# Every other megabyte of the feed-forward weights issued from ScalarE's queue instead of SyncE's

## The chip, the cores and the metric

The kernel runs as one program on all 8 cores of one Trainium2 chip. Each core loads all weights from HBM for itself and computes 64 of the 512 tokens. Nothing is exchanged between cores. The metric is the device time of the slowest core in microseconds (us). TensorE is called PE here, VectorE DVE, ScalarE ACT and SyncE SP.

## The reference

One layer of a diffusion backbone, in float32, with 512 tokens of width 2048 and 256 context tokens:

```python
mod = silu(c) @ w_ada + b_ada                      # six vectors of 2048
u = modulate(rms_norm(x, norm1_g), sh1, sc1)
mix, _, _ = _mixer(u, ...)                         # w_in, recurrence, pooling, Fourier, gates, w_out
x = x + g1 * mix
v = modulate(rms_norm(x, norm2_g), sh2, sc2)
gate, up = split(v @ w_ffn_in, 2)                  # 2048 x 11264
x = x + g2 * ((silu(gate) * up) @ w_ffn_out)       # 5632 x 2048
return rms_norm(x, norm_f_g)
```

## The kernel before

**The stream.** All weights arrive as one list of entries, `ORDER`, 356 long: 319 of 1 MB (128 partitions x 2048 float32) and 36 of 256 KB, and `LAST`, a megabyte that is sent in three pieces. SP issues one DMA for each entry in that order (L562 to L587). An entry lands in a slot. There are 16 slots of a megabyte in the second half of the kernel: seven of the ring `w_raw`, and nine named `late_raw` that take over memory which earlier stages have left. `SLOT` gives each entry its slot and the entries that must have been used before. SP waits for these on `panel_used`, which PE raises once for each entry.

**The feed-forward part.** It begins at the entry that is called 0 here and has 132 entries, 0 to 131. Entries 0 to 87 are 22 panels of 4 (`ff_gate` 0, `ff_up` 0, `ff_gate` 1, ...), and entries 88 to 131 are the 4 panels `down`, of 11. From entry 1 on the planner's slots are a plain rotation: entry e takes the slot of entry e - 16.

**Steps.** Every engine runs over the same list `STEPS`, one step for each entry and three more. At the step of entry e, PE waits until e has landed (`has_landed`) and does 4 float32 matmuls with it (L643; a trace shows each as two). Behind a panel whose last entry is s come these: at step s + 1, ACT copies the bank out (`evacuate`, L851) and PE, after entry s + 1, turns the copy (`turn`, L699, 8 instructions). At step s + 2, ACT takes silu (a gate panel, L885) or DVE multiplies (an up panel, L1123) or adds the residual (a down panel, L1085), in which case PE also adds up squares one step later (L727). PE's two banks alternate: the first entry of panel p waits until panel p - 2 is evacuated. ACT does nothing else in this part.

**The end.** `last_panel` takes the three pieces of `LAST` (L657, L660), and behind it stands a fixed chain: turn (L693), squares (L746), root (L965), reciprocal (L1289), result (L1293), store.

Of the kernel before, what the change touches and what calls it, by code (L numbers as in the profile page):

```python
# [50 lines left out]
ENTRY = 2048  # L51
# [58 lines left out]
PANEL_AT = {(what, j): p for p, (what, j, _) in enumerate(PANELS)}  # L110
# [6 lines left out]
def width(entry):  # L117

    if entry[0] == "wide" or (entry[0] == "panel" and PANELS[entry[1]][0] == "pool"):
        return SMALL  # L120
    return ENTRY


def stream_order():


    vec = [("ada_v", a, t) for a in ADA_V for t in range(KT)]
    wide = [("wide", GROUPS + h, q) for h in range(HEADS) for q in range(4)]
    mixer = entries_of(MIXER)
    mixed = [{"v": vec, "w": wide}.get(kind, mixer).pop(0) for kind in MIX]  # L130
    assert not vec and not wide and not mixer
    return entries_of(ADA) + mixed + entries_of(TAIL + OUT + FFN + DOWN)
# [10 lines left out]
ORDER = stream_order()  # L143
LAST = ("panel", PANEL_AT["down", 3], HT // KC - 1)
PIECES = (0, 2, 3, 4)


WIDE_BEFORE, PANEL_BEFORE, VEC_BEFORE = {}, {}, {}
# [8 lines left out]
def slots():  # L157

    short = [n for n, e in enumerate(ORDER) if width(e) == SMALL]

    left = ([("wide", GROUPS + HEADS - 1, 3)] * LATE_INPUT + [("panel", PANEL_AT["out", 0], 0)] * LATE_LRU
            + [("ada_v", G2, KT - 1)] * LATE_VECTOR)
    last = [-1] * (RING * ENTRY // SMALL)
    for e in left:
        last += [ORDER.index(e)] * (ENTRY // SMALL)
    count, placed = {}, {}
    for n, e in enumerate(ORDER):
        w = width(e)  # L170
        if w == SMALL:
            choice = [((RING - 1) * ENTRY + i * SMALL, w) for i in range(ENTRY // SMALL)]
        elif n <= short[-1]:
            choice = [(i * ENTRY, w) for i in range(RING - (n > short[0]))]
        else:
            choice = [(i * ENTRY, w) for i in range(RING + LATE) if last[i * ENTRY // SMALL] < n]
        blocks = {c: range(c[0] // SMALL, (c[0] + w) // SMALL) for c in choice}
        slot = min(choice, key=lambda c: max(last[b] for b in blocks[c]))
        count[slot] = count.get(slot, 0) + 1
        placed[e] = (slot, count[slot], [ORDER[i] for i in sorted({last[b] for b in blocks[slot]}) if i >= 0])  # L180
        for b in blocks[slot]:
            last[b] = n
    return placed


SLOT = slots()
# [196 lines left out]
def build(nc, stream, small, gate_weights, x_all_in, x_own_in, prm_in, c_row_in, const_in, out):  # L383
    with ExitStack() as stack:
# [121 lines left out]
        def sem(name):  # L506
            return stack.enter_context(nc.semaphore(name))

        landed = {slot: sem(f"landed_{slot[0]}_{slot[1]}") for slot in sorted({slot for slot, _, _ in SLOT.values()})}
# [7 lines left out]
        panel_used, ada_v_done, normed = sem("panel_used"), sem("ada_v_done"), sem("normed")  # L517
# [17 lines left out]
        sq_f_done, sum_f_done, root_f, result_ready = sem("sq_f_done"), sem("sum_f_done"), sem("root_f"), sem("result_ready")  # L535
        piece_landed = [sem(f"piece_landed{i}") for i in range(len(PIECES) - 1)]
        last_columns, last_x2, last_squared = sem("last_columns"), sem("last_x2"), sem("last_squared")
# [5 lines left out]
        def raw(entry, first, n):  # L543

            here = SLOT[entry][0][0]
            if here < RING * ENTRY:
                return w_raw[:, here + first:here + first + n]
            return late[here // ENTRY - RING][:, first:first + n]
# [8 lines left out]
        @block.sync  # L557
        def _(sp):
            sp.dma_start(prm[:, :], prm_in).then_inc(prm_landed, 16)
            sp.dma_start(c_row[0:1, :], c_row_in).then_inc(c_row_landed, 16)  # L560
            nbig = nsmall = 0
            for n, entry in enumerate(ORDER):  # L562
                if n in X_STEPS:
                    q = X_STEPS[n]
                    sp.dma_start(x_all[:, 4 * q:4 * q + 4, :], x_all_in[:, 4 * q:4 * q + 4, :]).then_inc(x_landed[q], 16)
                if n == 2:
                    sp.dma_start(const[:, :], const_in[:, 0:C_COUNT]).then_inc(const_landed, 16)
                    sp.dma_start(counts_flat[0:1, :], const_in[0:1, C_COUNT:NCONST]).then_inc(counts_landed, 16)
                    sp.dma_start(own_first[0:1, :], x_own_in[0:1, 0, 0:1]).then_inc(own_landed, 16)
                slot, _, before = SLOT[entry]  # L570
                for last in before:

                    if last[0] == "panel":
                        sp.wait_ge(panel_used, PANEL_BEFORE[last] + 1)
                    elif last[0] == "ada_v":
                        sp.wait_ge(ada_v_done, VEC_BEFORE[last] + 1)
                    else:
                        sp.wait_ge(wide_used, WIDE_BEFORE[last] + 1)
                if width(entry) == SMALL:
                    sp.dma_start(raw(entry, 0, SMALL), small[nsmall]).then_inc(landed[slot], 16)  # L580
                    nsmall += 1
                elif entry == LAST:
                    for i, (a, z) in enumerate(zip(PIECES, PIECES[1:])):
                        sp.dma_start(raw(entry, a * PW, (z - a) * PW), stream[nbig][:, a * PW:z * PW]).then_inc(piece_landed[i], 16)
                else:
                    sp.dma_start(raw(entry, 0, ENTRY), stream[nbig]).then_inc(landed[slot], 16)  # L586
                    nbig += 1  # L587
            for n in (0, 2):
                part = slice(PT * n, PT * n + PT)
                sp.wait_ge(result_ready, n + 1)  # L590
                sp.dma_start(out[:, part, :], result[:, part, :]).then_inc(out_stored[0], 16)
            sp.wait_ge(out_stored[0], 32)
            sp.wait_ge(out_stored[1], 32)
            sp.wait_ge(own_landed, 16)

        @block.tensor
        def _(pe):
# [48 lines left out]
            def last_panel(entry):  # L646

                _, p, c = entry
                pe.wait_ge(columns_used, PANEL_AT["ff_up", D_FF // PW - 1] + 1)
                for piece, (a, z) in enumerate(zip(PIECES, PIECES[1:])):  # L650
                    pe.wait_ge(piece_landed[piece], 16)
# [176 lines left out]
        def _(act):  # L828
# [148 lines left out]
            def squares_of(ks):  # L977

                for k in ks:
                    act.wait_ge(x_landed[k // 4], 16)  # L980
                    if k >= SQUARES:
                        act.wait_ge(squares_added, k - SQUARES + 1)
                    act.activation(squares[:, k % SQUARES, :], x_all[:, k, :], ACT.Square).then_inc(squared, 1)

            def own_squares():

                act.wait_ge(own_copied, 4)
                act.activation(sq_own[:, :, :], x_own[:, :, :], ACT.Square).then_inc(own_squared, 1)

            def token_sums_out():  # L990

                act.wait_ge(sums_ready, 1)
                act.activation(token_sums[:, :], bank[:, 3, 0:2 * OWN], ACT.Copy).then_inc(sums_out, 1)
                act.wait_ge(counts_spread, 1)
                act.activation(counts_flat[:, :], bank[:, 7, 0:GROUPS * GRID_W], ACT.Copy).then_inc(counts_out, 1)
# [8 lines left out]
            def root1_of():  # L1004

                act.wait_ge(summed, 1)
                for b, a, z in ((4, 0, T), (5, T, TALL), (6, TALL, TALL + OWN)):
                    ins = act.activation(rstd[:, a:z], bank[:, b, 0:z - a], ACT.Sqrt, bias=eps_t[:, :], scale=1.0 / D)
                ins.then_inc(root1, 1)
# [13 lines left out]
            def input_high(q):  # L1023
# [6 lines left out]
                for k in range(4 * q, 4 * q + 4):  # L1030
# [5 lines left out]
                        act.wait_ge(u_affine_odd, k // 2 + 1)  # L1036
                    act.activation(u_hi[:, k, :], x_all[:, k, :], ACT.Copy).then_inc(u_hi_done, 1)

            for s, (entry, _, tasks, _) in enumerate(STEPS):
                if s in SQUARE_STEPS:  # L1040
                    squares_of(SQUARE_STEPS[s])
                if s == SUM_STEP:
                    own_squares()
                    token_sums_out()
                    root1_of()
                    c_row_of()
                if s in NORM_AT:
                    x_turned_of(NORM_AT.index(s))
                if entry and entry[:2] == ("wide", GROUPS):
                    input_high(entry[2])  # L1050
                if entry and entry[0] == "wide":
                    high(entry)
                for t in tasks:
                    task(*t)
# [406 lines left out]
```

## Time and profile before

| | |
|---|---|
| time, 3 runs | 1075.45 us median (1075.32 to 1080.01) |
| time of the profiled execution | 1075.1 us |
| its span, core 0, the slowest | 1073.3 us |
| spans of the other cores | 1064.8 to 1072.0 us |
| PE, DVE, ACT busy | 849.3, 379.1, 296.7 us (79%, 35%, 28%) |
| moved by the 16 DMA engines | 355.14 MB, mean 331 GB/s |
| packets of SP's queue | 97.0% of the 16 engines' span |

All times of rows are those of core 0 unless said otherwise. A queue's share is the time its packets took over 16 engines and the span. In a row of instructions, "x8" is the number of records. "us to landing" of a DMA runs from its issue to the last of its semaphore increments. The TensorE clock is given as a share of its full 2.4 GHz.

### The profile page before, as it was taken

To read this page: it belongs to the slowest core of one execution; us is meant where nothing else is said; L and a number is where in the kernel's file an instruction comes from. 1 tells how busy PE (TensorE), PEld (TensorE's weight loads), DVE (VectorE), ACT (ScalarE), POOL (GpSimd) and SP (SyncE) were. 2 spreads that over 40 slices of the span, in tenths; PEclk is the share of its full clock that TensorE was granted. 3 is DMA by queue.
4 is the path that set the end of the run, shared out by engine and by line. 5 is a ranking of instruction groups with operands and counts; after the bars stand their busy time and mean duration, and the time that the engine had idled before them with its cause. 6 is when DMAs were issued, how large, how long until landed. Compare 5 with 4: busy or idle time off the path is not lost.

```text
span 1073.3 us, 9718 instructions; the slowest of 8 cores (1064.8 to 1073.3 us)
## 1 busy us (share of the span) xinstructions
PE 849.3 (79%) x3778; PEld 405.2 (38%) x3778; DVE 379.1 (35%) x565; ACT 296.7 (28%) x468; POOL 0.2 (0%) x4
## 2 busy tenths in 40 slices
PE   2699978986897887896975788999877776767676
PEld 0245524663663545464521334333222222212222
DVE  2642267676996776866613111100000000000001
ACT  2431136255446555562644101100000000000000
POOL 0000000000000000000000000000000000000000
PEclk9689989998898998898998897788789999999999
DMA  9999999999999999999999999999999999999994
GB/s 291 335 309 331 340 341 333 341 339 330 327 342 336 331 338 336 304 329 341 335 343 343 341 332 345 339 333 339 347 336 342 339 340 336 340 343 335 339 338 176
DMA packets 54194, 355.14 MB, mean 331 GB/s; under 512 B 6020, under 2 KB 6661, under 8 KB 12805
## 3 DMA queue, kind: packets, MB, share of 16 engines
q1 hardware_dynamic: 52710, 352.17, 97.0%
q10 hardware_dynamic: 1440, 2.36, 0.7%
q8 instruction: 31, 0.51, 0.2%
q14 instruction: 13, 0.11, 0.0%
HBM read 353.98 MB, written 0.52 MB: 330 GB/s over the span
## 4 chain that ended last, share of the span: by engine, by line
DMA 56%; PE 27%; DVE 10%; issue 3%; ACT 2%; SPq 1%; DVEq 0%; ACTq 0%
DMA late_raw<-in_stream 28%; DMA w_raw<-in_stream 24%; PE bank L643 16%; DMA w_raw<-in_small 5%; DVE w_raw L1076 4%; PE bank L699 3%; PE bank L789 1%; PE bank L678 1%; DVE xcv_even L1173 1%; PE bank L681 1%; PE bank L679 1%; PE bank L777 1%; DVE w_lo L1068 1%; DVE lb L1184 1%; SPq L586 1%
## 5 line engine op out<-in xcount | busy, mean ns | idle before, releaser
L1076 DVE SCALAR_TENSOR_TENSOR w_raw<-w_raw,c_row 128x2048 f32<-128x2048 f32 x64 | 145.5, 2287 | 70.1 <-DMA w_raw<-in_stream 69.9
L851 ACT ACTIVATE turned<-bank 128x512 f32<-128x512 f32 x66 | 39.3, 597 | 461.6 <-PE bank L643 390.1
L678 PE MATMUL bank<-u_hi,w_hi 128*128 128x512 f32 (+1 forms) x256 | 97.4, 380 | 44.9 <-DVE w_lo L1068 19.8
L643 PE MATMUL bank<-late_raw,v_f 128*64 128x512 f32 x392 | 105.8, 671 | 31.1 <-DMA late_raw<-in_stream 20.0
L643 PE MATMUL bank<-w_raw,own_u 128*64 128x512 f32 x424 | 105.7, 631 | 21.2 <-DMA w_raw<-in_stream 12.7
L643 PE MATMUL bank<-w_raw,v_f 128*64 128x512 f32 x312 | 82.5, 657 | 19.6 <-DMA w_raw<-in_stream 9.0
L1123 DVE TENSOR_TENSOR hid<-silu_f,bank 128x256 f32<-128x256 f32 x11 | 4.6, 421 | 256.1 <-PE bank L699 256.1
L643 PE MATMUL bank<-w_raw,c_cols 128*64 128x512 f32 x256 | 72.3, 701 | 27.8 <-DMA w_raw<-in_stream 27.8
L679 PE MATMUL bank<-u_lo,w_hi 128*128 128x512 f32 (+1 forms) x256 | 88.0, 363 | 0.0
L699 PEld LDWEIGHTS bank<-const,turned 128*128 128x128 f32 x512 | 65.8, 201 | 52.8 <-issue 52.4
L678 PEld LDWEIGHTS bank<-u_hi,w_hi 128*128 128x128 f32 x256 | 53.5, 209 | 73.1 <-DVE w_lo L1068 28.1
L699 PE MATMUL bank<-const,turned 128*128 128x64 f32 x512 | 73.7, 290 | 1.5 <-issue 1.5
L681 PE MATMUL bank<-u_hi,w_lo 128*128 128x512 f32 (+1 forms) x256 | 71.0, 361 | 0.0
L643 PEld LDWEIGHTS bank<-late_raw,v_f 128*64 128x64 f32 x392 | 28.2, 148 | 102.0 <-issue 50.6
L643 PE MATMUL bank<-late_raw,hid 128*64 128x512 f32 x192 | 46.5, 604 | 24.7 <-DMA late_raw<-in_stream 20.6
L643 PEld LDWEIGHTS bank<-w_raw,own_u 128*64 128x64 f32 x424 | 28.6, 142 | 77.5 <-issue 54.9
L679 PEld LDWEIGHTS bank<-u_lo,w_hi 128*128 128x128 f32 x256 | 53.4, 209 | 7.0 <-issue 0.2
L838 ACT ACTIVATE w_hi<-w_raw 128x512 fp32r<-128x512 f32 x32 | 20.1, 629 | 126.7 <-DMA w_raw<-in_small 126.5
L643 PE MATMUL bank<-w_raw,hid 128*64 128x512 f32 x152 | 38.3, 629 | 17.1 <-DMA w_raw<-in_stream 15.8
L643 PEld LDWEIGHTS bank<-w_raw,v_f 128*64 128x64 f32 x312 | 22.0, 145 | 65.2 <-issue 37.5
L681 PEld LDWEIGHTS bank<-u_hi,w_lo 128*128 128x128 f32 x256 | 43.4, 208 | 0.0
L643 PEld LDWEIGHTS bank<-w_raw,c_cols 128*64 128x64 f32 x256 | 18.1, 154 | 64.4 <-issue 37.0
(188 smaller groups left out, 807.2 us busy)
## 6 DMA issues: line engine op xcount, KB each, us to landing
w_raw<-in_stream SPq DMA_DIRECT2D x225, 1024.0 KB, 17.1
late_raw<-in_stream SPq DMA_DIRECT2D x94, 1024.0 KB, 33.9
w_raw<-in_small SPq DMA_DIRECT2D x36, 256.0 KB, 14.6
x_all<-in_x_all SPq DMA_DIRECT2D x4, 1536.0 KB, 23.1
gate_w<-in_gate_weights ACTq DMA_DIRECT2D x8, 256.0 KB, 9.0
late_raw<-in_stream SPq DMA_DIRECT2D x1, 512.0 KB, 34.4
late_raw<-in_stream SPq DMA_DIRECT2D x2, 256.0 KB, 25.7
const<-in_const SPq DMA_DIRECT2D x1, 420.0 KB, 20.4
```

The costliest lines, as they stand in the source:

```text
L586: sp.dma_start(raw(entry, 0, ENTRY), stream[nbig]).then_inc(landed[slot], 16)
L643: ins = pe.matmul(bank[half, p % 2, :], rows, raw(entry, i * PW, PW), start=k < 2, stop=k >= last_k - 1)
L678: pe.matmul(bank[:, b, 0:z - a], high, u_hi[:, k, a:z], start=k == 0, stop=False)
L679: pe.matmul(bank[:, b, 0:z - a], high, u_lo[:, k, a:z], start=False, stop=False)
L681: ins = pe.matmul(bank[:, b, 0:z - a], low, u_hi[:, k, a:z], start=False, stop=k == KT - 1)
L699: ins = pe.matmul(cols[:, t, :], turned[:, p % 2, t * P:t * P + P], pair, start=True, stop=True)
L777: ins = pe.transpose(bank[:, 7, t * P:t * P + P], x_all[:, k, t * P:t * P + P], ident[:, :])
L789: ins = pe.matmul(here, x_turned[:, k % 2, t, :], tokens[:, t, :, :], start=t == 0, stop=t == T // P - 1)
L838: act.activation(w_hi[:, u % HI_RING, :], raw(entry, 0, SMALL), ACT.Copy).then_inc(hi_done, 1)
L851: act.activation(turned[:, p % 2, :], bank[:, p % 2, :], ACT.Copy).then_inc(evacuated, 1)
L1068: dve.tensor_tensor(lows(entry, 0, SMALL), raw(entry, 0, SMALL), w_hi[:, u % HI_RING, :].bitcast(F32), ALU.subtract).then_inc(lo_done, 1)
L1076: dve.scalar_tensor_tensor(src, src, 1.0, c_row[:, :], ALU.mult, ALU.mult, accum_out=mod2[:, a - G1, t:t + 1]).then_inc(ada_v_done, 1)
```

## The change

A constant `AHEAD`, 11, and a list `BY_ACT` are added: the entries 17, 19, 21, ... 129 of the feed-forward part, 57 of its 132. SP passes these over; it does not wait for their slots either. ACT issues them, each at the head of the step that lies 11 before the entry's own, behind a wait for the slot's last user. So entry e is issued by ACT at step e - 11, ahead of the evacuation or use that stands in that step. Everything else, the slots, the order of PE's work and the semaphores, stays.

```diff
+AHEAD = 11
+BY_ACT = ORDER[ORDER.index(("panel", PANEL_AT["ff_gate", 2], 1)):ORDER.index(LAST):2]
+BIG_BEFORE = {e: sum(width(o) == ENTRY for o in ORDER[:n]) for n, e in enumerate(ORDER)}
...
             for n, entry in enumerate(ORDER):
...
+                if entry in BY_ACT:
+                    nbig += 1
+                    continue
                 slot, _, before = SLOT[entry]
...
+            def bring(entry):
+                slot, _, before = SLOT[entry]
+                for last in before:
+                    assert last[0] == "panel"
+                    act.wait_ge(panel_used, PANEL_BEFORE[last] + 1)
+                act.dma_start(raw(entry, 0, ENTRY), stream[BIG_BEFORE[entry]]).then_inc(landed[slot], 16)
+
             for s, (entry, _, tasks, _) in enumerate(STEPS):
+                if s + AHEAD < len(ORDER) and ORDER[s + AHEAD] in BY_ACT:
+                    bring(ORDER[s + AHEAD])
```

## Rows read from the trace of the kernel before

**Rows 1.** The page: its 40 slices of DMA share (tenths) and rate.

```profile
DMA  9999999999999999999999999999999999999994
GB/s 291 335 309 331 340 341 333 341 339 330 327 342 336 331 338 336 304 329 341 335 343 343 341 332 345 339 333 339 347 336 342 339 340 336 340 343 335 339 338 176
```

**Rows 2.** Stretches: length, busy (records) of PE, PEld, DVE, ACT, POOL, PEclk, DMA share, GB/s.

```profile
605.00:617.00 12.00, 9.69 (x51) 4.23 (x50) 0.74 (x2) 3.43 (x11) 0.00 (x0) 1.00 1.00 339
629.00:635.00 6.00, 5.64 (x26) 2.71 (x28) 0.26 (x2) 0.60 (x1) 0.00 (x0) 0.84 1.01 335
635.00:641.00 6.00, 6.00 (x26) 2.42 (x26) 1.24 (x5) 0.42 (x1) 0.00 (x0) 0.81 0.99 358
714.00:728.00 14.00, 14.00 (x62) 5.66 (x63) 0.42 (x1) 0.98 (x2) 0.00 (x0) 0.81 0.99 335
850.00:900.00 50.00, 34.94 (x162) 11.98 (x162) 0.84 (x2) 3.15 (x6) 0.00 (x0) 1.00 0.99 339
950.00:1000.00 50.00, 32.99 (x144) 9.78 (x144) 1.28 (x5) 1.61 (x3) 0.00 (x0) 1.00 1.00 338
1050.00:1060.00 10.00, 6.52 (x28) 1.80 (x30) 0.00 (x0) 0.00 (x0) 0.00 (x0) 1.00 0.77 277
```

**Rows 3.** DMA issues between 672 and 1062 us: count, KB each, median us to landing.

```profile
late_raw<-in_stream SPq DMA_DIRECT2D x64, 1024.0 KB, 34.3
w_raw<-in_stream SPq DMA_DIRECT2D x51, 1024.0 KB, 33.2
```

**Rows 4.** SP's instructions of L586: duration ns min/median/max, first and last start.

```profile
L586 SPq DMA_DIRECT2D late_raw<-in_stream x94: 327/2613/8665, 526.2 to 1023.0; - x94
```

**Rows 5.** PE in order of time: start us, us, line, operation, count [idle before].

```profile
672.50 3.56 PE L643 MATMUL bank<-late_raw,v_f 128*64 128x512 f32 x8 [2.07 <-DVE v_f L1218]
685.62 2.33 PE L643 MATMUL bank<-w_raw,v_f 128*64 128x512 f32 x8
694.18 1.29 PE L699 MATMUL bank<-const,turned 128*128 128x64 f32 x8
695.40 6.53 PE L643 MATMUL bank<-late_raw,v_f 128*64 128x512 f32 x24
...
734.63 2.33 PE L643 MATMUL bank<-late_raw,v_f 128*64 128x512 f32 x8
737.12 2.33 PE L643 MATMUL bank<-late_raw,v_f 128*64 128x512 f32 x8 [0.16 <-DMA late_raw<-in_stream]
740.49 2.33 PE L643 MATMUL bank<-late_raw,v_f 128*64 128x512 f32 x8 [1.04 <-DMA late_raw<-in_stream]
```

**Rows 6.** ACT in order of time, at the head of the part.

```profile
682.40 0.60 ACT L851 ACTIVATE turned<-bank 128x512 f32<-128x512 f32 x1 [11.62 <-PE bank L643]
685.72 0.38 ACT L885 ACTIVATE silu_f<-bank 128x256 f32<-128x256 f32 x1 [1.42 <-PE bank L699]
```

**Rows 7.** Waits between 680 and 1060 us: total us, times, longest.

```profile
ACT turned L851 <- PE bank L643: 295.9, 25, 34.1
```

**Rows 8.** ACT's own DMAs: issues (ns min/median/max), landing, share.

```profile
L841 ACTq DMA_DIRECT2D gate_w<-in_gate_weights x8: 334/334/412, 0.7 to 516.4; - x8
DMA to landing us min/median/max: 3.7/9.0/9.7
```

**Rows 9.** The page: issues of the whole kernel beside it.

```profile
w_raw<-in_stream SPq DMA_DIRECT2D x225, 1024.0 KB, 17.1
w_raw<-in_small SPq DMA_DIRECT2D x36, 256.0 KB, 14.6
gate_w<-in_gate_weights ACTq DMA_DIRECT2D x8, 256.0 KB, 9.0
```

**Rows 10.** Stretches around ACT's second and last such DMA (columns of rows 2).

```profile
242.00:247.00 5.00, 3.86 (x20) 2.19 (x17) 2.89 (x4) 4.40 (x8) 0.00 (x0) 1.00 1.00 300
247.00:252.00 5.00, 4.99 (x30) 3.21 (x28) 4.06 (x4) 0.00 (x0) 0.00 (x0) 1.00 0.99 315
252.00:257.00 5.00, 2.99 (x10) 0.78 (x10) 1.75 (x4) 2.38 (x3) 0.00 (x0) 1.00 1.01 360
...
515.00:520.00 5.00, 5.00 (x31) 4.38 (x30) 4.75 (x6) 4.97 (x12) 0.00 (x0) 1.00 0.99 342
520.00:525.00 5.00, 4.84 (x28) 3.93 (x27) 3.50 (x4) 4.53 (x6) 0.00 (x0) 1.00 0.99 356
525.00:530.00 5.00, 5.00 (x29) 2.45 (x29) 1.12 (x1) 2.58 (x4) 0.00 (x0) 1.00 1.01 318
```

**Rows 11.** PE at full clock and at the end, in order of time.

```profile
600.62 3.65 PE L643 MATMUL bank<-late_raw,lru_own 128*64 128x512 f32 x16 [0.75 <-ACT turned L851]
604.21 1.10 PE L699 MATMUL bank<-const,turned 128*128 128x64 f32 x8
...
1043.34 1.10 PE L727 MATMUL bank<-sq,ones 128*128 128x64 f32 x8
...
1061.75 1.94 PE L643 MATMUL bank<-w_raw,hid 128*64 128x512 f32 x8 [0.52 <-DMA w_raw<-in_stream]
1063.51 1.88 PE L657 MATMUL bank<-late_raw,hid 128*64 128x512 f32 x6
```

## The prediction

> **What bounds the kernel now.** I read the page first. The slices show the 16 DMA engines at nine tenths or more from the first to the last but one, at about 340 GB/s [rows 1]. PE is busy 79% of the span, so the next question was which of the two sets the feed-forward part. The stretches answer it: from 850 to 900 and from 950 to 1000 us the DMA share is 0.99 and 1.00 while PE works 34.94 and 32.99 of 50 us [rows 2]. In order of time PE is seen to work without a gap from 672.50 us and to meet its first wait for a DMA at 737.12 [rows 5]. That is entry 25 (six panels of 4 lie before it, and entry 24 starts at 734.63). Entry 130 starts at 1061.75, again on a landing [rows 11]. Between them lie 105 entries and 324.6 us, so the stream delivers one entry in 3.09 us, and entry e lands at about 660 + 3.09 e. PE needs less: a panel from 685.62 to 695.40 is 9.78 us against 12.4 for its 4 entries.
>
> Two more views say how the queue stands. A megabyte of this part lands 33.2 to 34.3 us after its issue [rows 3], which is 10.9 entries of 3.09 us in flight. SP's issue instruction itself takes 2613 ns in the median and up to 8665, where an unhindered one takes 327 [rows 4]: SP's queue is full and pushes back. So the data path is saturated, with eleven megabytes queued behind it. A second queue can shorten the time only if it raises the rate. What it surely does is change the order in which bytes arrive.
>
> **The change part by part.** *Issue cost.* ACT gets 57 issues of 334 ns [rows 8], 19 us in all. They lie in ACT's waits for PE, 295.9 us between 680 and 1060 [rows 7]. SP loses as many. Cost nothing; if that cover were gone, an evacuation would be late by one or two issues, 0.3 to 0.7 us, and PE needs it only two panels on.
>
> *The new waits.* Entry e is issued at step e - 11 and waits for entry e - 16, that is, for PE's entry five steps back. The evacuation that can stand in the same step waits for the entry one step back, which is later. So nothing queued behind the new wait (evacuate, silu, square) becomes late, nor do DVE and PE, which wait for these. ACT runs to its next evacuation as soon as a use is done: in the 4-entry panels it issues two megabytes, 13 and 15 entries ahead of what PE has just done. Cost nothing.
>
> *Bytes.* The same 57 MB and the same packets. What two queues do to the rate is shown only where ACT loads gate weights beside SP's stream. Over the seven stretches in which such a load moves, the first and last of them [rows 10], the rates are 315, 330, 331, 335, 350, 330 and 356 GB/s, mean 335; the fourteen stretches next to them have a mean of 335 too. I take a change of rate of 0. The bounds are 1% either way of the 390 us from 672 to 1062, so 3.9 us down or up, because the rates of neighbouring stretches of 14 and 50 us differ by about that (335 and 339 [rows 2]).
>
> *Order of arrival.* This is the term that counts. ACT's 256 KB land 9.0 us after issue, while SP's 256 KB take 14.6 and its megabytes 17.1 [rows 8, 9]: what comes on ACT's queue does not stand behind what SP has queued, it shares the engines with it. The Trainium skill says this too: each DMA engine round-robins between the queues it has work for (DMA: Bandwidth & Descriptors, Queues, rings and completion order). The 9.0 us agree with it.
>
> Now walk the start. ACT comes to step 6 behind its silu at 685.72 + 0.38 [rows 6], at 686.1 us. By 660 + 3.09 e, entries 0 to 8 have landed and SP has 9 to 16 and two or three even ones queued. ACT issues 17 and 19 into an empty queue. They take half of the engines, 6.2 us an entry, so SP's 9, 10, 11, 12 land near 689.2, 695.4, 701.6 and 707.7 instead of 687.8, 690.9, 694.0 and 697.1. PE, which would want entry 12 at 701.8 (695.40 + 6.53 less an overlap [rows 5]), waits. ACT's 21 and 23 (issued 695.5) land by 711, its 25 and 27 (issued when PE has turned behind entry 12, near 711.7) by 724, its 29 and 31 (near 732) by 745, 33 and 35 after them. PE waits for SP's 13, 14, 15, 16, 18, ... and reaches entry 24 near 750, where the stream before delivered it at 734.2: some 16 us late. These are five entries, namely the odd 25 to 33, that have landed too early. From there both queues need two entries for each panel and get equal shares, so the stock of five odd entries stays, and the DMA engines never run dry (SP keeps about eight even entries queued, as far as the slots reach).
>
> Then the end. The total of bytes by any time is as before, so the last piece lands as before, at 1063.5 at the latest, where L657 starts [rows 11]. But with five odd entries in stock, ACT's queue is empty when PE stands at 120, and SP's 120, 122, ... 130 and 131 land one after the other, 3.09 us apart: counted back from 1063.5, entry 120 at 1045.0. For each, PE has two entries to do. At full clock an entry is 1.80 us (two from 600.62 to 604.21), a turn and a sum of squares 1.10 each [rows 11]. Entries 120 to 130, one turn and one sum make 11 x 1.80 + 2.2 = 22.0 us: PE is through at 1067.0 and not at 1063.5. **Cost 3.5 us.** At a granted clock of 0.81, a mean between its two levels of 1.2 and 2.4 GHz, an entry is 2.14 us (9.78 us less 1.22 for the turn, over 4) and a turn 1.22, so 11 x 2.14 + 2.4 = 26.0 and the cost is 7.5 us. The granted clock has been 1.00 for some 200 us by then, but the rows also show it fall: PE was 81% busy from 605 to 617 at 1.00, and when it worked without a gap from 629 on, the clock was 0.84 and then 0.81 [rows 2]. The end is again a stretch without gaps after one of 70%. With three entries in stock the cost is near 0.5 us (entry 124 lands at 1051.1, seven entries take 12.6), with seven it is 4.5 at full clock. I take 4.5 us: nearer to the full clock, some of it given to the lower one. The bounds are 0.5 and 9 us.
>
> The Trainium skill has a rule on the same clock (TensorE: Matmul & The Clock Gate, Part 1): PE that stays busy is granted the full 2.4 GHz. On core 0 the rows show the reverse from 629 us on. By the rule alone the cost is the full-clock one, 3.5 us.
>
> **The sum.** Issue 0, waits 0, rate 0, order +4.5 us. Span 1073.3 + 4.5 = 1077.8; the profiled execution's own time is 1075.1, so 1079.6; the median of the runs is 0.35 above that: 1080.0 us, 0.4% slower. A measurement of this kernel can tell about 0.5%, 5.4 us, from no change, so "the same" reaches from 1070.1 to 1080.8, and the forecast lies in it.
>
> **The rivals.** *A, the forecast (0.55):* order changes, rate does not. 1076 to 1085, about a third of it over 1080.8.
> *B, the order hardly changes (0.20).* For it: SP's issues are pushed back at about eleven megabytes in flight, and if that limit holds for both queues together, ACT's issue is pushed back too, by 2.6 us a time [rows 4], which its waits hide, and nothing gets far ahead. Against it: ACT's loads overtake SP's [rows 9], though at a time when SP's queue was not full. Time 1075.5, 1074 to 1077. The Trainium skill's rule gives the same: DMAs issued from several engines run on the same 16 DMA engines, and a second issuer saves only issue time (DMA: Bandwidth & Descriptors, Issuing engines are not separate DMA queues). By it alone: 1075.5.
> *C, two queues raise the rate (0.13), the other side.* The mechanism is in the DMA engines: while a packet of one queue is held up, one of the other moves. It decides when it wins more than the 4.5 us of the end and 5.4 on top, 9.9 of 390 us, so from 2.5% on (339 to 347.6 GB/s). For it: single stretches reach 358 and 360 GB/s [rows 2, 10], so the engines can move more than 340 for some microseconds. Against it: 335 and 335 with and without ACT's loads. With 3%: 11.7 us off, 1068.
> *D, a lower rate, or a PE that runs at 0.81 for longer (0.12).* Two places of HBM are read in turn. 1% less is 3.9 us more: 1084; with the end at 0.81 as well, 1087. For it speaks only that nothing excludes it.
>
> **How the numbers follow.** Over 1080.8: a third of A and nearly all of D, 0.18 + 0.11 = 0.29. Under 1070.1: C without its smaller gains, 0.10, and a little for smaller causes, 0.12. The same: 0.59. The range from 1071 to 1085 leaves out most of C and half of D, under 0.2. A's own range is 1076 to 1085.
>
> **What would show it.** In the new profile: (1) 57 issues of L1053 or near it on ACTq, about 334 ns each (B: some of microseconds). (2) The page's rates unchanged at 335 to 343 GB/s (C: 348 and more). (3) ACT's megabytes land much sooner after issue than SP's, some 12 to 20 us against 35 to 50. (4) PE waits for DMA between 700 and 735 us, where it did not wait, and then finds odd entries landed and even ones not: waits at every second entry. (5) From about 1045 us to the end PE has no gaps, and entry 130 starts near 1066 where it was 1061.75. (6) The granted clock of that stretch, 1.00 or 0.81, tells 3.5 from 7.5 us. I would be wrong above all if the rate moved, since 1% of it weighs as much as the whole walk, or if the stock of early entries did not last to the end.

## The result, and the profile after

| | before | after |
|---|---|---|
| time, 16 runs each | 1075.74 us median | 1082.29 us median |
| ratio | | 1.0068, 95% interval 1.0043 to 1.0093 |
| time and span of the profiled execution | 1075.1, 1073.3 us | 1077.58, 1075.7 us (core 1) |
| moved by the DMA engines | 355.14 MB, 331 GB/s | 355.14 MB, 330 GB/s |

The change makes the kernel 0.7% slower, 7.3 us of 1075.7, between 4.6 and 10.0. The medians are of all 16 executions, the ratio is of those in which no die of the chip ran slower than the other, and so it isn't quite the quotient of the medians (1.0061). The time lies in the predicted range (1071 to 1085), and on the side of the forecast (1080.0), but beyond it: the outcome "slower" had 0.29 and "the same" 0.59.

The slices of the page answer to [rows 1]. They show the same rate; only the last slice is emptier, 86 GB/s. It was 176 on core 0 before, and 172 on core 1, whose page this is now:

```profile
DMA  9999999999999999999999999999999999999992
GB/s 291 331 344 337 339 335 336 340 335 336 320 343 334 338 341 332 346 328 343 334 334 347 340 338 338 340 342 337 339 337 340 340 338 338 336 342 335 339 338 86
```

The DMA view from 672 to 1064 us, beside [rows 3], shows the two queues' shares and then their issues with the median us to landing:

```profile
q1 hardware_dynamic: 9834, 69.42, 52.7%
q10 hardware_dynamic: 8208, 59.77, 44.4%
...
late_raw<-in_stream ACTq DMA_DIRECT2D x35, 1024.0 KB, 25.0
w_raw<-in_stream SPq DMA_DIRECT2D x29, 1024.0 KB, 46.9
late_raw<-in_stream SPq DMA_DIRECT2D x28, 1024.0 KB, 47.2
w_raw<-in_stream ACTq DMA_DIRECT2D x22, 1024.0 KB, 23.7
```

A megabyte of ACT lands 24 to 25 us after its issue, one of SP 47 us. Where all took 33 to 34 before, one kind has become early and the other late. ACT's issues, with their durations, answer to [rows 8]; the view of L1053:

```profile
L1053 ACTq DMA_DIRECT2D late_raw<-in_stream x35: 334/512/794, 674.8 to 1012.2; - x35
L1053 ACTq DMA_DIRECT2D w_raw<-in_stream x22: 334/334/443, 674.4 to 1018.3; - x22
```

ACT is not pushed back. PE in order of time on core 1, where L651 is the L643 of [rows 5]:

```profile
689.11 3.68 PE L651 MATMUL bank<-late_raw,v_f 128*64 128x512 f32 x8 [4.78 <-DMA late_raw<-in_stream]
695.07 3.36 PE L651 MATMUL bank<-late_raw,v_f 128*64 128x512 f32 x8 [2.28 <-DMA late_raw<-in_stream]
...
725.62 3.65 PE L651 MATMUL bank<-w_raw,v_f 128*64 128x512 f32 x16
```

Between 689 and 725 us PE is idle for 1.4 to 4.8 us ahead of six of its seven entries, where [rows 5] have no gap. From then on it takes entries mostly in twos, an early odd one behind a late even one. The end of the same core, beside [rows 11]:

```profile
1031.67 4.43 PE L651 MATMUL bank<-late_raw,hid 128*64 128x512 f32 x16 [0.95 <-DMA late_raw<-in_stream]
1037.33 4.43 PE L651 MATMUL bank<-late_raw,hid 128*64 128x512 f32 x16 [1.22 <-DMA late_raw<-in_stream]
1041.69 1.29 PE L707 MATMUL bank<-const,turned 128*128 128x64 f32 x8
1043.75 4.43 PE L651 MATMUL bank<-late_raw,hid 128*64 128x512 f32 x16 [0.78 <-DMA late_raw<-in_stream]
1048.11 1.29 PE L735 MATMUL bank<-sq,ones 128*128 128x64 f32 x8
1049.82 6.53 PE L651 MATMUL bank<-w_raw,hid 128*64 128x512 f32 x24 [0.42 <-DMA w_raw<-in_stream]
1056.18 4.38 PE L651 MATMUL bank<-late_raw,hid 128*64 128x512 f32 x16
1060.38 4.38 PE L651 MATMUL bank<-w_raw,hid 128*64 128x512 f32 x16
1064.58 2.27 PE L665 MATMUL bank<-late_raw,hid 128*64 128x512 f32 x6
```

The last wait is ahead of entry 124, at 1049.82. Behind it PE does the seven entries 124 to 130 without a gap, 2.11 us each. The stretches of core 1 say what the stream did meanwhile (columns of [rows 2]):

```profile
1040.00:1050.00 10.00, 8.80 (x42) 3.98 (x40) 1.28 (x5) 2.21 (x4) 0.00 (x0) 0.81 0.98 328
1050.00:1060.00 10.00, 10.00 (x40) 3.14 (x40) 0.00 (x0) 0.00 (x0) 0.00 (x0) 0.81 0.43 145
1060.00:1065.00 5.00, 5.00 (x22) 1.49 (x20) 0.00 (x0) 0.00 (x0) 0.00 (x0) 0.81 0.02 3
```

The same stretches of the same core in the kernel before:

```profile
1050.00:1060.00 10.00, 6.85 (x31) 2.02 (x30) 0.00 (x0) 0.00 (x0) 0.00 (x0) 1.00 0.42 140
1060.00:1065.00 5.00, 3.73 (x26) 2.83 (x24) 2.15 (x7) 1.84 (x6) 0.00 (x0) 1.00 0.00 0
```

And PE in order of time there, at entry 130 and the last:

```profile
1057.08 1.94 PE L643 MATMUL bank<-w_raw,hid 128*64 128x512 f32 x8 [0.50 <-DMA w_raw<-in_stream]
1058.85 1.88 PE L657 MATMUL bank<-late_raw,hid 128*64 128x512 f32 x6
```

On this core the stream ends in the same stretch in both, at a share of 0.42 and 0.43. But PE starts the last entry at 1064.58 and not at 1058.85, 5.7 us later, and what follows it takes 11.1 us to the end of the span (1075.7 less 1064.58) instead of 9.85 (1068.7 less 1058.85), since the granted clock is 0.81 and not 1.00. 5.7 + 1.3 = 7.0 us.

That this sum comes so near to 7.3 us is partly luck. Core 1 was one of the quicker cores before: the slowest spans of the two profiled executions are 1073.3 and 1075.7 us, only 2.4 apart, and the moment at which a core's stream ends differs by up to 8.5 us among the cores of one execution. What can be compared core by core is when PE starts the last entry against the end of the core's stream (the last half microsecond in which its DMA engines move more than 20 GB/s):

| | clock, 1050 to 1060 us | start of the last entry, against the end of the stream |
|---|---|---|
| before, all 8 cores | 1.00 | 0.5 to 1.3 us ahead of it |
| after, cores 2 to 7 | 1.00 | from 0.2 us ahead to 2.2 us behind it |
| after, cores 0 and 1 | 0.81 | 3.2 and 4.1 us behind it |

So PE is later than before on every core, by about 2 us on average at full clock and by 4 to 5 at 0.81. The profiled execution took 1077.58 us, less than any of the 16 whose median is given (1079.7 and more); what made those longer by some microseconds, this profile can't show.

### The profile page after: what moved, and what is told of

The parts are those of the page before. It is cut to its first block, busy times and chain, and to the rows that moved or that the text cites. A ratio compares the mean times of both kernels' runs of the same rounds, so it can differ in the third digit from the quotient of the medians.

```text
span 1075.7 us, 9718 instructions; the slowest of 8 cores (1067.7 to 1075.7 us)
## 1 busy us (share of the span) xinstructions
PE 871.7 (81%) x3778; PEld 419.9 (39%) x3778; DVE 378.8 (35%) x565; ACT 297.0 (28%) x468; POOL 0.2 (0%) x4
## 2 busy tenths in 40 slices
DMA packets 54194, 355.14 MB, mean 330 GB/s; under 512 B 6020, under 2 KB 6661, under 8 KB 12805
## 4 chain that ended last, share of the span: by engine, by line
DMA 47%; PE 36%; DVE 9%; issue 4%; ACT 3%; SPq 1%; DVEq 0%; ACTq 0%
DMA w_raw<-in_stream 32%; PE bank L651 21%; DMA late_raw<-in_stream 10%; DMA w_raw<-in_small 5%; PE bank L707 3%; DVE w_raw L1094 3%; PE bank L686 2%; PE bank L687 2%; PE bank L689 2%; PE bank L797 1%; PE bank L728 1%; PE bank L785 1%; DVE xcv_even L1191 1%; DVE lb L1202 1%; DVE lb L1200 1%
## 5 line engine op out<-in xcount | busy, mean ns | idle before, releaser
L859 ACT ACTIVATE turned<-bank 128x512 f32<-128x512 f32 x66 | 39.4, 598 | 448.9 <-PE bank L651 380.8
L651 PE MATMUL bank<-late_raw,v_f 128*64 128x512 f32 x392 | 106.1, 681 | 35.8 <-issue 19.0
L651 PE MATMUL bank<-w_raw,own_u 128*64 128x512 f32 x424 | 110.4, 657 | 15.4 <-DMA w_raw<-in_stream 6.7
L651 PE MATMUL bank<-w_raw,v_f 128*64 128x512 f32 x312 | 85.1, 677 | 26.6 <-issue 19.5
L651 PE MATMUL bank<-w_raw,c_cols 128*64 128x512 f32 x256 | 70.9, 688 | 27.7 <-DMA w_raw<-in_stream 27.7
L651 PEld LDWEIGHTS bank<-late_raw,v_f 128*64 128x64 f32 x392 | 29.6, 150 | 99.8 <-issue 76.2
L651 PE MATMUL bank<-late_raw,hid 128*64 128x512 f32 x192 | 55.3, 722 | 10.2 <-DMA late_raw<-in_stream 7.9
L651 PEld LDWEIGHTS bank<-w_raw,own_u 128*64 128x64 f32 x424 | 29.7, 147 | 74.5 <-issue 59.4
L651 PE MATMUL bank<-w_raw,hid 128*64 128x512 f32 x152 | 45.4, 745 | 12.2 <-DMA w_raw<-in_stream 10.3
L651 PEld LDWEIGHTS bank<-w_raw,v_f 128*64 128x64 f32 x312 | 22.9, 150 | 73.3 <-issue 57.7
L651 PEld LDWEIGHTS bank<-w_raw,c_cols 128*64 128x64 f32 x256 | 17.9, 152 | 63.6 <-issue 36.6
```

What stands on the lines that cost most here:

```text
L651: ins = pe.matmul(bank[half, p % 2, :], rows, raw(entry, i * PW, PW), start=k < 2, stop=k >= last_k - 1)
L859: act.activation(turned[:, p % 2, :], bank[:, p % 2, :], ACT.Copy).then_inc(evacuated, 1)
```

## The experiments

All ratios are to the kernel before, with 95% intervals. Theory 1 is that of the prediction, order of arrival and a catch-up at the end; theory 2 is a loss of rate by the second queue; theory 3 a PE held up by its clock wherever its waits come in twos. In every run PE's rows at the end show whether it still waits for landings or works without a gap.

**stop_109**: ACT stops early.

```diff
-BY_ACT = ORDER[ORDER.index(("panel", PANEL_AT["ff_gate", 2], 1)):ORDER.index(LAST):2]
+BY_ACT = ORDER[ORDER.index(("panel", PANEL_AT["ff_gate", 2], 1)):ORDER.index(("panel", PANEL_AT["down", 2], 0)):2]
```

> ACT takes the odd entries 17 to 109 (47 of the 57), SP all from 110 on. Theory 1 (odd entries land early, even ones late, and PE has two entries to do for each even one that lands at the end): the stock of early entries is used up by entry 109, the last 22 entries come in order at 3.09 us while PE needs 1.8 to 2.15, so the end costs nothing: ratio 1.000, within 0.002. Theory 2 (two queues cost rate, in proportion to the megabytes on ACT's queue): 47/57 of the loss, 1.0055. Theory 3 (PE's clock falls in the paired waits and PE becomes the bound wherever the waits are paired): about 1.005 as well.

Measured: 0.9996 (0.9981 to 1.0010). With 47 of the 57 megabytes still on ACT's queue the whole loss is gone. PE in order of time, on the slowest core:

```profile
992.08 8.63 PE L651 MATMUL bank<-late_raw,hid 128*64 128x512 f32 x32 [2.65 <-DMA late_raw<-in_stream]
1000.53 6.48 PE L651 MATMUL bank<-w_raw,hid 128*64 128x512 f32 x24
...
1025.35 2.33 PE L651 MATMUL bank<-late_raw,hid 128*64 128x512 f32 x8 [0.54 <-DMA late_raw<-in_stream]
1028.28 2.33 PE L651 MATMUL bank<-late_raw,hid 128*64 128x512 f32 x8 [0.60 <-DMA late_raw<-in_stream]
...
1060.15 4.79 PE L651 MATMUL bank<-w_raw,hid 128*64 128x512 f32 x16 [0.55 <-DMA w_raw<-in_stream]
1064.76 2.27 PE L665 MATMUL bank<-late_raw,hid 128*64 128x512 f32 x6
```

Behind the wait at 992 us PE catches up without another until 1025, and then waits for the stream at nearly every entry again. On all eight cores it starts the last entry 0.2 to 1.0 us ahead of the stream's end, as before. The clock is 0.81 here too (an entry lasts 2.33), and in the stretch from 850 to 900 us it is 0.86 with PE busy 40.19 us, as in the changed kernel (0.86 and 39.87), at no cost in time. That excludes theory 2, and theory 3 as it is put: a lower clock where the waits come in twos is not by itself a loss.

Its first half, that the clock falls there, is right all the same. The stretch from 850 to 900 us of the changed kernel on core 1, and of start_97 (below) on core 0, where the stream still comes in order at that time:

```profile
850.00:900.00 50.00, 39.87 (x160) 14.25 (x160) 0.84 (x2) 3.00 (x6) 0.00 (x0) 0.86 1.00 337
850.00:900.00 50.00, 35.17 (x164) 12.07 (x162) 0.84 (x2) 3.15 (x6) 0.00 (x0) 1.00 1.00 337
```

This holds on nearly every core of every profile. In the seven runs in which ACT already issues by then (the changed kernel, after_again, stop_109, stop_119, ahead_5, after_light, after_heavy) the clock of this stretch is 0.75 to 0.97 on all 56 cores. In the five in which the stream is still in order (the kernel before, start_97, start_121, before_heavy, before_light) it is 1.00 on 39 of 40 cores and 0.93 on one. While the stream is the bound, this costs nothing; at the end, where PE has to catch up, it does.

**start_97**: ACT starts late.

```diff
+BY_ACT = ORDER[ORDER.index(("panel", PANEL_AT["down", 0], 9)):ORDER.index(LAST):2]
```

> ACT takes only the odd entries 97 to 129 (17 of the 57). Theory 1: the stock builds within some 25 entries of the start and is there at the end, so nearly the whole loss is: 1.005 to 1.007. Theories 2 and 3: 17/57 of the loss, 1.002.

Measured: 1.0068 (1.0044 to 1.0091), as much as the changed kernel (that the last digit agrees is chance), with 17 megabytes on ACT's queue instead of 57. On its slowest core, the stretches at the end:

```profile
1060.00:1065.00 5.00, 5.00 (x22) 1.59 (x20) 0.00 (x0) 0.00 (x0) 0.00 (x0) 0.81 0.23 90
1065.00:1071.00 6.00, 6.00 (x26) 1.85 (x24) 0.00 (x0) 0.00 (x0) 0.00 (x0) 0.81 0.01 3
```

From 1065 to 1071 us next to nothing arrives (3 GB/s) and PE works all the time. On the four cores whose clock is below 1.00 here, PE starts the last entry 4.1 to 6.6 us behind the stream's end, on the four at 1.00 from 0.7 us ahead to 2.5 behind.

**stop_119**: as stop_109, but up to entry 119, 52 megabytes (`PANEL_AT["down", 2], 10` in the same place).

> ACT takes the odd entries 17 to 119 (52 of the 57). Theory 1: the stock of three to five early entries is used up by entry 119, then 11 entries come in order, and PE wins about 1 us on the stream with each: it has caught up at the end, 1.000 to 1.002. Theory 2 (loss in proportion to the megabytes on the second queue): 52/57, 1.006.

Measured: 0.9995 (0.9966 to 1.0025). Eleven entries in order are enough to catch up. The last five of ACT's megabytes make the difference between no loss and the whole of it: after_again, measured beside it, is at 1.0045.

**start_121**: ACT takes these last five alone.

```diff
+BY_ACT = ORDER[ORDER.index(("panel", PANEL_AT["down", 3], 0)):ORDER.index(LAST):2]
```

> ACT takes only the odd entries 121 to 129, 5 megabytes of the whole stream. Theory 1 (order of arrival): 121 is issued when PE stands near 105, 129 near 113, each overtakes SP's queue, and three or four of them are in stock when the even ones are still to come: 1.003 to 1.006. Theory 2 (loss in proportion to the megabytes on the second queue): 5/57 of the loss, 1.001 at most.

Measured: 1.0027 (1.0001 to 1.0054), the sign as theory 1 has it, the size just under what I had written, and the interval reaches down to no loss. Its slowest core runs at full clock:

```profile
1050.02 5.37 PE L651 MATMUL bank<-w_raw,hid 128*64 128x512 f32 x24
1055.22 3.60 PE L651 MATMUL bank<-late_raw,hid 128*64 128x512 f32 x16
1058.65 3.60 PE L651 MATMUL bank<-w_raw,hid 128*64 128x512 f32 x16
1062.09 1.88 PE L665 MATMUL bank<-late_raw,hid 128*64 128x512 f32 x6
```

It too has no wait from entry 124 on, at 1.7 us an entry. All eight cores are at full clock from 1050 to 1060 us and start the last entry 2.8 to 5.5 us behind the stream's end. Whether five megabytes cost less than 57 is not shown: the intervals of this run and of the changed kernel overlap, and by the mean span of the eight cores (median over the executions) start_121 costs 3.8 us and the changed kernel, in after_again, 3.8 too.

**after_light**: half of the work at the end, in 17 entries; part of the last product is left out.

```diff
+light = what == "down" and j >= 2 and 0 < c < (10 if j == 2 else 9)
-for i in range(width(entry) // PW):
+for i in range(2 if light else width(entry) // PW):
```

> The changed kernel with half of PE's matmuls left out in entries 111 to 119 and 122 to 129 (part of the last product is not computed); every byte is still moved on the same queues. Theory 1: PE needs about 1 us for such an entry, so it keeps up with the even ones at the end, and the loss is gone: 1.000, within 0.002. Theory 2 (rate): 1.007 as before, since the transfers are unchanged.

Measured: 1.0020 (0.9989 to 1.0051). The transfers are those of the changed kernel. The waits come back at the end, ahead of entries 126 and 128 among others:

```profile
1054.81 1.28 PE L652 MATMUL bank<-w_raw,hid 128*64 128x512 f32 x4 [1.16 <-DMA w_raw<-in_stream]
1055.91 1.23 PE L652 MATMUL bank<-late_raw,hid 128*64 128x512 f32 x4
1057.30 1.28 PE L652 MATMUL bank<-late_raw,hid 128*64 128x512 f32 x4 [0.16 <-DMA late_raw<-in_stream]
```

**before_light**, its control, is the kernel before with the same edit.

> The kernel before with half of PE's matmuls left out in entries 111 to 119 and 122 to 129 (part of the last product is not computed): the control of the light version of the changed kernel. All theories: the stream bounds it, 1.000 within 0.001. If it were faster, the light version's gain would not be that of the catch-up.

Measured: 1.0035 (1.0001 to 1.0070). I had expected 1.000. It is not faster, which is what the control was for: the light end gains nothing where PE is not the bound. But the control is not clean, and the interval all but reaches 1. On its slowest core, core 7, a light entry and then the full entry 130:

```profile
1053.15 1.98 PE L644 MATMUL bank<-w_raw,hid 128*64 128x512 f32 x4 [0.52 <-DMA w_raw<-in_stream]
1055.61 3.68 PE L644 MATMUL bank<-w_raw,hid 128*64 128x512 f32 x8 [0.47 <-DMA w_raw<-in_stream]
```

With so little work the granted clock fell: it is 0.50 to 0.61 from 1040 to 1050 us on all eight cores, where the kernel before has 0.93 to 1.00. Half an entry then takes 1.98 us, as long as a whole one before, and PE starts the last entry between 0.3 us ahead of the stream's end and 1.6 behind. That fits a small loss; no run tries it by itself.

**after_heavy** and **before_heavy**: more work at the end, in both kernels.

```diff
+if (what, j) == ("down", 3) and 3 <= c <= 8:
+    for i in range(2):
+        ins = pe.matmul(bank[0:OWN, (p + 1) % 2, :], rows, raw(entry, i * PW, PW), start=True, stop=True)
 ins.then_inc(panel_used, 1)
```

> The changed kernel with two further matmuls in each of the entries 124 to 129, into a bank that nobody reads: 12 matmuls of 0.46 us at full clock, 5.5 us, at 0.81 6.5 us. Theory 1: PE is the bound from about entry 124 on, so all of it is paid: 1.012 to 1.013 against the kernel before. If the end of the changed kernel were bound by landings, nothing or little would be: 1.007 to 1.008.

> The same 12 matmuls in the kernel before. There PE waits 0.5 to 1.6 us ahead of each of these entries, 6 us in all, so theory 1 expects 0.92 us per entry to go into the waits, and at most 1 us at the end: 1.000 to 1.001. If PE's work at the end were paid in full in either kernel: 1.005.

Measured: after 1.0128 (1.0079 to 1.0178), before 1.0028 (0.9995 to 1.0060). The dose was larger than meant. In the changed kernel, where PE has no gaps, one loaded entry follows the other like this:

```profile
1064.09 2.25 PE L651 MATMUL bank<-w_raw,hid 128*64 128x512 f32 x7
1066.18 1.45 PE L654 MATMUL bank<-w_raw,hid 128*64 128x512 f32 x3
...
1067.52 2.25 PE L651 MATMUL bank<-w_raw,hid 128*64 128x512 f32 x7
```

That is 3.43 us (1067.52 less 1064.09) instead of 1.80, so six entries carry 9.8 us more. In the kernel before, the stream's 3.09 us hide all but 0.34 us of each: 2.0 us expected by this, 3.0 measured (0.28%). In the changed kernel the measured increase over its own 1.0068 is 0.60%, 6.5 us, with 0.45% (after_again) 8.9 us. The changed kernel's own ratio comes from other measurements than these two. So PE's work at the end is paid for the most part where the entries come in twos, and mostly hidden where they come in order.

**ahead_5**: `AHEAD = 5`.

> AHEAD 5 instead of 11, the same 57 megabytes on ACT's queue. In the 4-entry panels ACT then issues 7 and 9 entries ahead of PE and not 13 and 15. Theory 1: two or three early entries in stock instead of five, and an end cost of 0 to 1.5 us: 1.000 to 1.002; if a megabyte lands too late, PE waits for ACT's queue and the time is above the changed kernel's. Theory 2: as the changed kernel, 1.007.

Measured: 1.0039 (1.0013 to 1.0065), more than I expected and less than the changed kernel. The reason I had overlooked: in a panel of 11 entries ACT meets no evacuation, so whatever `AHEAD` is, it runs up to what the slots allow. With 5, only 127 and 129 are held back behind the evacuation at step 121. The DMA view shows ACT's megabytes landing hardly sooner or later (22.4 and 25.3 us to landing) and SP's at 39.4 and 39.7. That is an argument from the code, not a separate run.

**after_again**: the changed kernel once more.

> The changed kernel once more, for the spread over cores: on each core the last stretch of the stream and the start of the matmuls on the last entry are compared with the granted clock. Theory 1: 1.004 to 1.009; cores whose clock is 1.00 at the end start the last entry 1 to 3 us later behind the stream's end than in the kernel before, cores at 0.81 some 4 to 7 us later.

Measured: 1.0045 (1.0028 to 1.0061), inside the interval of the first measurement and below its middle. In the profile of the first, core 4 has a clock of 1.00 to the end:

```profile
1052.43 5.37 PE L651 MATMUL bank<-w_raw,hid 128*64 128x512 f32 x24
1057.63 3.60 PE L651 MATMUL bank<-late_raw,hid 128*64 128x512 f32 x16
1061.07 3.60 PE L651 MATMUL bank<-w_raw,hid 128*64 128x512 f32 x16
1064.50 1.88 PE L665 MATMUL bank<-late_raw,hid 128*64 128x512 f32 x6
```

Its stretch from 1050 us:

```profile
1050.00:1060.00 10.00, 10.00 (x52) 3.90 (x50) 0.00 (x0) 0.00 (x0) 0.00 (x0) 1.00 0.68 238
```

It does the same seven entries in 12.1 us (1052.43 to 1064.50) that take core 1 14.8 us, and its stream ends later (0.68 of that stretch and not 0.43), so it is less far behind. The clock thus decides about 2.7 us in these entries, and in the chain behind them about 1 us (10.7 and 11.1 us on cores 0 and 1, 9.8 to 10.3 on the others).

No kernel tried is faster than the one before: the two best, stop_109 and stop_119, are the same as it within a few tenths of a percent.

## Why the prediction was right where it was, and where it missed

- *Issue cost 0, new waits 0.* Right. ACT's issues take 0.33 to 0.79 us, and stop_119, with 52 of them and their waits, costs nothing.
- *Rate 0.* Right: 335 to 340 GB/s with both queues, core 1's stream ends in the same stretch as before, and 47 and 52 megabytes on ACT's queue cost nothing (stop_109, stop_119). The Trainium skill's sentence (DMA: Bandwidth & Descriptors, Issuing engines are not separate DMA queues) that DMAs of different issuing engines run on the same 16 DMA engines and interleave agrees with this for the rate (335 to 340 GB/s); for the time of this kernel it did not settle the matter, since what counts is which megabyte comes first. Rival C, a higher rate, and the lower rate of rival D are refuted. The other half of D, a PE that runs at 0.81 for longer, came true and is part of the cost.
- *Order of arrival.* Right as a mechanism, and shown: the loss comes with ACT's last five megabytes (stop_119 against the changed kernel), not with their number (start_97), and goes with PE's work (after_light). Rival B, that the order hardly changes, is refuted by 24 against 47 us to landing. The prediction had said 12 to 20 us against 35 to 50, and entry 130 near 1066 us, where on core 1 entries 129 and 130 begin at 1060.38.
- *The size of that term, +4.5 us, is what was mis-sized.* It measured 7.3 us (4.6 to 10.0), in the second measurement 4.8 (3.0 to 6.6). Several things inside it were off, in opposite directions. The stock of five early entries was somewhat too large: in my walk ACT's megabytes landed 12 to 16 us after issue, they take 24 to 25, some four entries of 6.2 us are under way, and PE's last wait is ahead of entry 120 on two cores only, of 122 on five and of 124 on core 1. The cost on one core came out smaller for it at either clock: PE is late by 2.2 us on average on the six cores at 1.00, where I had 3.5, and by 4.6 on the two at 0.81, where I had 7.5. Against this the clock was given too little weight. The two slowest cores are the two at 0.81, and I had left out that the fixed chain behind the last entry runs at that clock too, 0.9 and 1.3 us there. I took the mean of a core, too, where the metric takes the slowest of eight, hence a core at 0.81 if there is one. A slip besides: with three entries in stock the prediction's own sum gives 0.2 us (1051.1 + 12.6 against 1063.5) and not 0.5, which only moves a bound. That the time fell into the range thus owes something to errors that offset each other.
- *The clock.* I leaned towards 1.00 at the end because the clock had been 1.00 for some 200 us before. But that was the clock of the old order: with entries in twos it is below 1.00 long before the end (stop_109). Nor is 0.81 a mean of the two levels: on core 1 it is 0.81 in each half microsecond from 1050 to 1065 us, and an entry lasts 2.11 us there each time. The Trainium skill (TensorE: Matmul & The Clock Gate, Part 1) says that PE at work is granted the full clock, which by itself would have given the full-clock cost. The same Part warns of a third state, 13/16 of the clock (81.2%), to which a peak-current limit takes a whole die while several of its cores run dense matmuls. The 0.81 of the rows agrees with the size of that; that it holds for the whole die they do not bear out, as from 1050 to 1060 us cores 0 and 1 are at 0.81 and cores 2 and 3, of the same die, at 1.00 (each by the time of its own span). Which mechanism grants the 0.81, no run here shows.
- *The chances.* The forecast put "slower" at 0.29 because a third of its own case lay above 1080.8. With 7.5 us for 0.81 and a slowest core out of eight, that share should have been larger.

What stays open is how much of the 7.3 us is stock and how much is clock. The order of arrival moves the clock, as the twelve profiles show, but within a run it still differs from core to core, and no run holds it fixed while the stock changes.

## What to carry to other kernels

A second DMA queue beside a full one does not raise a saturated rate, but its transfers overtake what is queued in the first: the total ends at the same time, in another order. Where the consumer has less than twice the stream's speed (here 1.8 to 2.1 us an entry against 3.09), entries that came early are paid back at the end, when the late ones arrive one after the other and each brings two to do. Work that comes in bursts can also be granted a lower clock than the same work spread out, so a time per entry that was read from an even stream is too short for a catch-up. If a second queue is wanted for another reason, let the last dozen transfers come in order from one queue; stop_119 shows that this takes the whole cost away.

## What the runs showed of the hardware

- In the kernel before, SP's issue instruction is held for 2.6 us in the median with 11 megabytes under way [rows 3, 4]. With half of the stream on ACT's queue, the same row of SP has 328 ns in the median, though single issues are held for up to 12.2 us, and ACT's take at most 0.79 us; a megabyte of SP now takes 47 us to land.
- The granted clock stood at 0.81, between its levels of 1.2 and 2.4 GHz, for long stretches. In one and the same stretch, 850 to 900 us, it was 1.00 on 39 of 40 cores where the entries came evenly and 0.75 to 0.97 on 56 of 56 where they came in twos. PE's own load does not settle it alone: from 1050 to 1060 us core 1 and core 4 of one execution were both 100% busy, one at 0.81 and one at 1.00.
- Too little work lowers it as well: with half of the matmuls left out of the last entries of the kernel before, it was 0.50 to 0.61 from 1040 to 1050 us on all cores (0.50 is the lower level, 1.2 GHz).
- Two matmuls added to an entry cost 1.63 us (3.43 less 1.80), where two of its own take 0.9: the entry's own alternate between the two halves of the array's columns (lines of `panel`), the added ones went to one half. That the halves overlap is my reading; no run tried the added ones in two halves.
